# Moving the first product ahead of the later norms, and the block turns of cached keys, in a hybrid decoder step

## What was changed

The load of the norm's gain is issued ahead of the first weights, with a semaphore of its own, and the page table's load behind them. DVE lists the pages after the norm. For FIRST the norm's turned tiles take fixed banks 4 to 7 in turn. PE turns tiles 0 and 1, does the first product of tile 0 as soon as that tile's two banks are freed, turns the sample rows, and goes on. In decode, the turn of a unit's first block is placed at `u + 0.5` instead of `u + 1.2`, and that of the second at `u + 1.3` instead of `u + 1.75`, ahead of the unit's other DVE work.

```diff
             if stage == "N":
-                plan[q, "N"] = {(t, k): take_next(g, "all") for t in g.items for k in range(2)}
+                plan[q, "N"] = {(t, k): take(4 + (2 * i + k) % 4) if g is FIRST else take_next(g, "all")
+                                for i, t in enumerate(g.items) for k in range(2)}
...
             for i, t in enumerate(g.items):
                 yield when(q, "N", i + 0.5)
+                if q == 0 and i == 2:
+                    break
...
                 yield when(q, "Q", n)
-                if n == 0:
+                if q == 0 and n < 2:
+                    wait_free(pe, *(plan[q, "N"][g.items[n], k] for k in range(2)))
+                elif n == 0 or q == 0 and n == 2:
                     wait_free(pe, *plan[q, "N"].values())
+                if q == 0 and n == 1:
+                    pe.wait_ge(n_xn, 3)
+                    for k in range(2):
+                        turn_tile(pe, a["X0"][:, 2, k * 512:(k + 1) * 512], NS, plan[q, "N"][PT, k], 4)
...
                 if q == 0:
-                    dve.wait_ge(small_in, 16 * SMALL_LOADS)
+                    dve.wait_ge(mix_gain_in, 16)
...
+            if q == 0:
+                dve_list_pages(dve)
...
-                yield decode_when(u + 1.2)
+                yield decode_when(u + 0.5)
                 if u + 1 < DECODE_UNITS:
                     turn_keys(u + 1, halves(u + 1)[0])
+                yield decode_when(u + 1.3)
+                if u + 1 < DECODE_UNITS:
+                    turn_keys(u + 1, halves(u + 1)[1])
...
-                yield decode_when(u + 1.75)
-                if u + 1 < DECODE_UNITS:
-                    turn_keys(u + 1, halves(u + 1)[1])
...
+                    sp.dma_start(mix_gain, ins["norm_mix_g"][0].rearrange("(c p) -> p c", p=P)).then_inc(mix_gain_in, 16)
+                load_weights(sp, 0, "qa", 0)
+                with nc.allow_non_contiguous_dma(reason="small constants"):
                     sp.dma_start(table, ins["page_table"].rearrange("b n -> (b n)").rearrange("(a n) -> a n", a=1)
                                  .to_broadcast([P, DECB * PAGES])).then_inc(table_in, 16)
-                load_weights(sp, 0, "qa", 0)
                 with nc.allow_non_contiguous_dma(reason="small parameters"):
-                    sp.dma_start(mix_gain, ins["norm_mix_g"][0].rearrange("(c p) -> p c", p=P)).then_inc(small_in, 16)
...
             def _(dve):
-                dve_list_pages(dve)
```

More of the change, by code:

```diff
@@ L592, in bass_decoder_step @@
                              part=[take(0), take(1)], gate=[take(2), take(0)])
-        consts_in, ident_in, small_in = sem("consts_in"), sem("ident_in"), sem("small_in")
+        consts_in, ident_in, small_in, mix_gain_in = sem("consts_in"), sem("ident_in"), sem("small_in"), sem("mix_gain_in")
         x_in = sems("x_in", 3)
@@ L2330, in gather @@
                                     ).then_inc(row_in[j], 16)
-        SMALL_LOADS = 8
+        SMALL_LOADS = 7
         with nc.Block() as block:
```

## What the kernel has to compute

```python
h = rms_norm(x, norm_g)                 # x: 512 prompt rows, 32 sample rows, width 1024
qa, ka, va, qb, kb, vb, gb, ga_pre, gb_pre = split(h @ w_in)
# stick-breaking attention; the sample rows attend to 4096 cached positions of each sequence
z = q @ k.T * d ** -0.5 + bias          # k, v: pages of 128 rows, picked by page_table
a = exp(log_sigmoid(z) + suffix_sum(log_sigmoid(-z)));  o_a = a @ v
o_b = retention(qb, kb, vb, state)      # chunks of 128
x = x + (sigmoid(ga_pre) * (o_a @ w_a_up) + sigmoid(gb_pre) * (ob @ w_b_up)) @ w_out
# 8 heads pick 16 of 16384 experts for each row; then rows of u_tab and v_tab are gathered
x = x + peer(rms_norm(x, norm_ffn_g));  y = x + sigmoid(rms_norm(x, norm_ple_g) @ w_gate) * (p @ w_ple)
```

## Where the time went without the edit

| what | value |
|---|---|
| time, median of 3 runs (lowest to highest) | 2550.7 us (2547.57 to 2556.32) |
| the profiled execution: its time, its span in the trace | 2550.8 us, 2548.8 us |
| mean granted TensorE clock, share of full speed | 0.794 |
| busy: PE, PEld, DVE, ACT, POOL | 1623.2, 703.8, 1421.3, 375.0, 1504.1 us |
| 0 to 28 us: PE busy, DMA share | 5.51 us, 0.79 |
| 70 to 400 us: PE busy, granted clock | 270.84 of 330 us, 0.84 |
| 400 to 800 us: PE busy | 352.55 of 400 us |
| first gather of expert rows | at 744.06 us |
| 960 to 2549 us: DMA share | 0.96, then 0.97 from 1600 us on |

### Its profile

The page is one execution under the profiler, slowest core; times in us unless marked ns, Lnnn a source line. Parts: engine busy times, 40 slices in busy tenths (PEclk is TensorE's granted clock), DMA queues, the critical chain, the costliest instruction groups (busy, mean ns, idle before and its releaser), DMA issues.

```text
span 2548.8 us, 27239 instructions
## 1 busy us (share of the span) xinstructions
PE 1623.2 (64%) x9892; PEld 703.8 (28%) x9892; DVE 1421.3 (56%) x3359; ACT 375.0 (15%) x807; POOL 1504.1 (59%) x1428
## 2 busy tenths in 40 slices
PE   6789779889986767948895698262352322433227
PEld 2444444434443344323332233020010000110002
DVE  2554654433335767645656755447677467675551
ACT  1321213223221122011110111010010000000001
POOL 1243443423345676656567655767777877777873
PEclk9789869999997877978998799575576566766559
DMA  6577897877779988999999988999999999999996
GB/s 220 201 265 264 301 340 266 317 256 265 279 245 357 357 332 305 403 345 318 403 379 408 399 327 336 381 375 392 392 381 355 346 389 383 405 363 376 325 378 243
DMA packets 269700, 851.85 MB, mean 334 GB/s; under 512 B 30912, under 2 KB 40416, under 8 KB 268928
## 3 DMA queue, kind: packets, MB, share of 16 engines
q0 software_dynamic: 197376, 715.22, 74.9%
q1 hardware_dynamic: 69792, 127.94, 14.1%
q10 hardware_dynamic: 2400, 6.95, 0.7%
HBM read 832.44 MB, written 17.56 MB: 333 GB/s over the span
## 4 chain that ended last, share of the span: by engine, by line
POOL 30%; PE 14%; DMA 10%; issue 9%; DVE 2%; ACT 0%; POOLq 0%; ACTq 0%; DVEq 0%
POOL arena L2329 29%; DMA arena<-in_peer_v_dram,arena 8%; PE ps L462 7%; PE ps L2318 4%; POOL arena L2326 1%; DMA arena<-in_peer_w_q_dram 1%; PE ps L1139 1%; DMA arena<-in_w_in_dram 0%; PE ps L791 0%; PE ps L789 0%; DMA arena<-in_w_out_dram 0%; PE ps L1071 0%; PE ps L803 0%; PE ps L716 0%; PE ps L1104 0%
## 5 line engine op out<-in xcount | busy, mean ns | idle before, releaser
L2230 DVE CUSTOM_DVE_ANT_0 arena<-arena 128x1024 f32<-128x1024 f32 x544 | 645.7, 1224 | 474.8 <-DMA arena<-in_peer_u_dram,arena 466.1
L2329 POOL DMA_INDIRECT arena<-in_peer_u_dram,arena x544 | 608.2, 1118 | 334.3 <-issue 161.0
L2318 PE MATMUL ps<-arena 128*32 128x512 f32 x2176 | 384.5, 835 | 612.1 <-DMA arena<-in_peer_v_dram,arena 612.1
L2329 POOL DMA_INDIRECT arena<-in_peer_v_dram,arena x544 | 608.3, 1118 | 214.3 <-issue 160.4
L462 PE MATMUL ps<-arena 128*128 128x512 f32 (+1 forms) x1472 | 677.1, 613 | 29.3 <-DMA arena<-in_w_in_dram 12.8
L462 PEld LDWEIGHTS ps<-arena 128*128 128x128 f32 (+1 forms) x1472 | 275.0, 193 | 410.6 <-issue 362.8
L2318 PEld LDWEIGHTS ps<-arena 128*32 128x32 f32 x2176 | 80.4, 135 | 853.9 <-issue 853.2
L2525 POOL DMA_INDIRECT arena<-in_cache_v_dram,arena x128 | 125.6, 981 | 296.5 <-PE ps L899 273.1
L1830 DVE STREAM_TRANSPOSE arena<-arena 128x1024 f32<-128x1024 f32 x128 | 156.5, 1234 | 107.2 <-DMA arena<-in_cache_k_dram,arena 55.9
L2525 POOL DMA_INDIRECT arena<-in_cache_k_dram,arena x128 | 121.6, 950 | 160.3 <-DVE arena L1830 118.8
L843 PE MATMUL ps<-arena 128*32 128x128 f32 x2048 | 85.2, 315 | 38.8 <-DVE arena L1830 38.7
(11 more groups left out here) (229 smaller groups left out, 1616.9 us busy)
## 6 DMA issues: line engine op xcount, KB each, us to landing
arena<-in_w_in_dram SPq DMA_DIRECT2D x104, 512.0 KB, 10.0
arena<-in_peer_w_q_dram SPq DMA_DIRECT2D x32, 512.0 KB, 10.4
arena<-h_for_experts POOLq DMA_DIRECT2D x80, 128.0 KB, 10.2
arena<-in_peer_u_dram,arena POOLq DMA_INDIRECT x544, 9.2
arena<-in_peer_v_dram,arena POOLq DMA_INDIRECT x544, 7.7
arena<-in_w_b_up_dram SPq DMA_DIRECT2D x16, 512.0 KB, 10.1
arena<-in_w_out_dram SPq DMA_DIRECT2D x16, 512.0 KB, 8.4
arena<-in_x_prompt_dram SPq DMA_DIRECT2D x8, 512.0 KB, 6.2
```

What stands on the lines that cost most here:

```text
L2230: dve.tensor_tensor_reduce(ring[j], ring[j], HREP[:, g, :], 1.0, 0.0, ALU.mult, ALU.add, A16[:, p, 4 * g + a:4 * g + a + 1]).then_inc(u_us ...
L2318: last = pe.matmul(ps[32 * g:32 * g + 32, V_SUM + n, :], DG[:, p, 4 * g + a, :], ring[4 * a + g][:, n * 512:(n + 1) * 512], start=(first_o ...
L2329: pool.indirect_dma_start(ring[j], None, table, bass.IndirectOffsetOnAxis(ap=IDX[:, i % 3, 4 * g + a:4 * g + a + 1], axis=0)).then_inc(row ...
```

## A guess before measuring

PE's order of work was taken to set the pace up to the first expert gather at 744 us. The start's 7 us plus decode's 12 less 3 gave 16 us, so 2535 us, range 2514 to 2558.

## Timing with the edit

Run time went up by 0.78%.

| what | before | after |
|---|---|---|
| time, median of 16 runs each (lowest to highest) | 2552.39 us (2539.88 to 2563.57) | 2571.2 us (2560.0 to 2581.49) |
| after / before, 95% interval | | 1.0078 [1.0062, 1.0094] |
| span of the profiled execution | 2548.8 us | 2566.7 us |
| mean granted TensorE clock, share of full speed | 0.794 | 0.794 |
| first scores of decode on PE | 91.8 us | 87.4 us |

The kernel became slower by 0.78%, some 20 us. The first gather of expert rows comes 18.4 us later (762.5 less 744.1), and the span is 17.9 us longer, so the loss lies in front of that gather. The first scores still come 4.4 us earlier; between them and the first gather 22.8 us are lost.

What follows compares the result with a forecast made beforehand.

Steps and rivals of the forecast that it cites:

- What the front gains should arrive at the end nearly whole: Up to the first expert gather at 744 us, PE's order sets the pace, so gains there reach the end nearly whole.
- The start: At the kernel's front, PE turns two tiles by about 16 us, 11 us sooner; 7 us of that was taken.
- The pause that was to take back the rest: At the front, tile 0's product pauses for the first weights' second half, issued at about 14.57 us.
- The turns' gain in decode: In decode, earlier turns remove a third to a half of PE's 35.8 us wait for turned keys: 12 us.
- its reason: In decode, the second block's turn moves away from the next scores, which supports the 12 us gain.
- 3 us back: In decode, DVE waits more for key gathers and holds back stage work queued behind: 3 us lost.
- The way to a slower kernel that was named: In decode, DVE stops at unlanded gathers, PE waits: 55.9 us doubles, costing 28 us, about 2572 us; slower's chance 0.16.

## Looking back

### Why the prediction was wrong

The main cause of the measured 0.78% is the pair of early turns under a hold: with the changed start alone the kernel took 0.9984 of the time before, with both early turns as well 1.0078. There are three buffers for turned keys, so the second block turned in slot `u`, which belongs to unit `u + 1`, needs a buffer back that the scores of unit `u` read. PE does those scores at `u + 1.25`. Turned at `u + 1.3`, right behind them in the order, the block makes DVE wait for PE: DVE's idle time there rose from 44.8 to 189.4 us. What stands in DVE's queue behind the hold is then what PE waits for, and with the first block at `u + 0.5` one more turn of 1.25 us stands there, ahead of the stage work. The timeline of the changed kernel shows it, in the retention stage (line 1841 is the turn, 1873 the end of the unit's sums, 1981 DVE's stage work on scores, 977 PE's next product):

```profile
300.60 1.25 DVE L1841 STREAM_TRANSPOSE arena<-arena 128x1024 f32<-128x1024 f32 x1 [3.60 <-PE ps L852]
...
305.48 0.15 DVE L1873 COPY arena<-arena 128x1 f32<-128x1 f32 x1
305.56 1.25 DVE L1841 STREAM_TRANSPOSE arena<-arena 128x1024 f32<-128x1024 f32 x1
...
306.84 0.29 DVE L1981 TENSOR_TENSOR arena<-ps,arena 128x128 f32<-128x128 f32 x1
...
307.19 0.49 PE L977 MATMUL ps<-arena 128*128 128x128 f32 x2 [3.76 <-DVE arena L1981]
```

DVE was held 3.60 us, did the second turn and the unit's sums, then the next first turn at 305.56 us, and only then line 1981; PE had waited 3.76 us for that. In the kernel with the first turn alone put back, the same stretch of the timeline is:

```profile
290.18 1.25 DVE L1841 STREAM_TRANSPOSE arena<-arena 128x1024 f32<-128x1024 f32 x1 [2.11 <-PE ps L852]
...
295.06 0.15 DVE L1873 COPY arena<-arena 128x1 f32<-128x1 f32 x1
295.25 0.29 DVE L1981 TENSOR_TENSOR arena<-ps,arena 128x128 f32<-128x128 f32 x1
...
295.59 0.49 PE L977 MATMUL ps<-arena 128*128 128x128 f32 x2 [2.58 <-DVE arena L1981]
...
297.68 1.25 DVE L1841 STREAM_TRANSPOSE arena<-arena 128x1024 f32<-128x1024 f32 x1 [0.22 <-DVE arena L1962]
```

And in the kernel before, at the same place of PE's work (line 968 is 977 of after, 1970 is 1981):

```profile
290.01 0.49 PE L968 MATMUL ps<-arena 128*128 128x128 f32 x2 [1.09 <-DVE arena L1970]
```

With the first turn put back, line 1981 follows the sums at once, at 295.25 us, and the turn comes at 297.68 us, behind the stage work. At this one place, 1.09 of the 3.76 us were there before, 1.5 more stand in the kernel with the second turn early, and 1.2 more with the first turn early too.

The kernel with the first turn alone put back measured 0.9997 of the time before, with DVE still held for 174.9 us. The hold isn't free there: PE's waits for DVE's other work and for the retention state were 18.9 us longer than with the changed start alone (42.3 against 23.4 us). But those for turned keys were 16.5 us shorter (24.8 against 41.3 us), so that the early second turn nearly paid for itself. The early first turn gained nothing more there (24.5 us) and added 18.8 us behind DVE's other work. With the second turn alone put back, the hold is back at what it was (45.6 us), and the time was 1.0028. With a fourth key buffer, which cut the hold from 217.2 to 55.0 us, early and late turns measured the same (1.0245 and 1.0249, both with one weight buffer less), while the early turns with three key buffers took 1.0336. So the hold tips the balance; it isn't the whole price. Even without it the early turns cost 23.7 us in PE's waits for DVE's other work and the state, against the 25.5 us that they gained in those for turned keys. And the early first turn alone, which is never held like that and gains nothing, took 1.0028 against the 0.9984 of the changed start alone, at the edge of the noise.

The Trainium skill's page "PSUM — Partial Sum Buffer", section "Engine vs sequencer instructions", says that VectorE's queue is strictly first in, first out. The trace agrees: line 1981 starts at 306.84 us, only behind the turn of 305.56 us.

Point by point:

- "What the front gains should arrive at the end nearly whole" held, with the other sign: the first expert gather came 18.4 us later and the span grew by 17.9 us.
- The start, forecast at 7 us, of 11 us that PE was to begin sooner: the first product came 10.3 us earlier (17.19 instead of 27.46 us). The pause that was to take back the rest was expected in tile 0's product; that ran without a break, and it was a later product that waited for its weights (3.51 and 1.80 us). The first scores came 4.4 us earlier. With the start alone, nothing was left of it at the first expert gather (745.2 against 744.1 us), and the time was 0.9984, interval 0.9958 to 1.0009, so that a gain of 7 us (0.27%) is neither shown nor ruled out. Why those weights came late, when the key gathers had moved to 30.12 us, no run shows.
- The turns' gain in decode, forecast at 12 us, was right: PE's waits for turned keys fell by 14.2 us, from 38.7 to 24.5 us. So was its reason, that the second block's turn moves away from the next scores: with only the first turn early these waits stayed at 39.5 us.
- The step that failed is the "3 us back", the price of DVE standing at its turns with the stage work queued behind. It was looked for at the key gathers alone, and so was the way in which the kernel would become slower, by a doubling of DVE's 55.9 us there. That wait rose to 63.4 us only. The wait that grew was the one for the scores, which stood in `turn_keys` and in the trace (44.8 us), and which the prediction didn't count. What it cost PE was 27.0 us more behind DVE's other work (15.9 to 42.9 us) and 9.4 us more for the retention state (10.8 to 20.2 us), whose loads wait in the program for DVE's work on the sequences before. So it was 36 us instead of 3.
- The way to a slower kernel that was named had half of the mechanism: PE did come to wait for DVE's stage work, but behind the scores more than behind the gathers. Its 2572 us lay next to the 2571.2 us measured by luck, since the doubling that it priced didn't come. Issuing the key gathers earlier halved DVE's wait for them (33.7 us) and left the time at 1.0060. PE's waits for DVE's other work still fell there from 42.9 to 33.8 us, so a part of the gathers in the loss isn't ruled out.

The runs leave open how the loss divides between the 1.25 us of the turn itself, the order of the other DVE work behind the hold, and the gathers, and whether the two early turns together cost more than one by one: the times can't tell the excess (0.0094 against 0.0044 + 0.0013, by ratios to the time before) from noise.

### What to carry to other kernels

Before an operation is moved forward on an engine that executes in order, list every wait inside it, and read for each what releases it: one that is released by the operation just ahead of it in the common order binds the two engines together, however idle the moved one is. Price the move by the work that queues behind that wait and who needs it, not by the wait that it is meant to remove. If a buffer is what binds them, one more buffer can end most of the hold (here 217.2 to 55.0 us), but what its memory was worth elsewhere has to be measured: here the weight buffer given up cost more than all that the turns could.

### What the runs showed unexpectedly

One weight buffer of 512 KB less, five instead of six, with one weight load moved behind the state loads, made the changed kernel slower from 1.0078 to 1.0336 of the time before, some 66 us (0.0258 of 2552 us). The first expert gather came 42.6 us later with it (805.1 against 762.5 us), so about a third arises behind that gather; why, no run shows. Ahead of it, PE's waits for weights from 85 to 700 us rose from 9.3 to 24.2 us.

Moving work earlier on one engine brought the gain that was forecast, and the kernel still became slower: the engine that gained 14.2 us in one wait lost 36 us in two others.
